# First norm in blocks of a whole chunk, and q and k heads of a tile squared and rooted together

**Profiler page.** How to read it: one execution, slowest core, us unless ns; L and a number is a source line. 1 busy time by engine, 2 the same in 40 slices (tenths; PEclk the granted TensorE clock), 3 DMA queues, 4 the chain that set the end, 5 groups by cost and what they waited for, 6 DMA issues and landing times.

```text
span 1125.8 us, 20274 instructions; the slowest of 8 cores (1114.8 to 1125.8 us)
## 1 busy us (share of the span) xinstructions
PE 955.0 (85%) x7138; PEld 465.8 (41%) x7138; DVE 397.0 (35%) x747; ACT 433.3 (38%) x713; POOL 227.7 (20%) x302
## 2 busy tenths in 40 slices
PE   0358788888578779797698888999999999999998
PEld 0224334345344334344343344444444444444453
DVE  2665565654222652535235443222211222111111
ACT  2245666565345666677835552111111111000000
POOL 2225344534513232221042330000000000000000
PEclk9979889999689989898888999999999999999999
DMA  9885423122957457572984122454422220531311
GB/s 280 299 261 143 113 80 109 47 76 78 88 119 144 100 118 134 127 117 32 198 260 150 75 85 38 94 94 85 84 39 38 38 39 1 187 129 59 132 57 56
DMA packets 59475, 123.93 MB, mean 110 GB/s; under 512 B 21104, under 2 KB 33904, under 8 KB 55280
## 3 DMA queue, kind: packets, MB, share of 16 engines
q1 hardware_dynamic: 51600, 82.15, 24.2%
q0 software_dynamic: 7200, 36.29, 18.5%
q10 hardware_dynamic: 576, 4.19, 1.2%
HBM read 122.98 MB, written 26.33 MB: 133 GB/s over the span
## 4 chain that ended last, share of the span: by engine, by line
PE 54%; ACT 13%; SPq 9%; DVE 8%; issue 8%; DMA 4%; POOL 3%; ACTq 1%; DVEq 0%; POOLq 0%
PE ps L1317 54%; SPq L414 9%; DVE arena L1062 2%; POOL arena L633 2%; ACT arena L727 1%; DVE arena L925 1%; ACT arena L847 1%; ACT arena L673 1%; DMA arena<-xt 1%; DMA arena<-w_qk 1%; ACT arena L787 1%; ACT arena L691 1%; DMA arena<-w_ada 1%; ACT arena L736 1%; DVE arena L1229 1%
## 5 line engine op out<-in xcount | busy, mean ns | idle before, releaser
L1317 PE MATMUL ps<-arena 128*128 128x512 bf16 (+6 forms) x6802 | 935.1, 308 | 147.8 <-DVE arena L943 28.7
L1317 PEld LDWEIGHTS ps<-arena 128*128 128x128 bf16 (+1 forms) x6802 | 445.7, 101 | 629.4 <-issue 281.0
L787 ACT ACTIVATE arena<-ps 128x1024 bf16<-128x1024 f32 (+1 forms) x160 | 139.4, 893 | 86.0 <-PE ps L1317 84.4
L1243 DVE TENSOR_TENSOR arena<-ps,arena 128x512 bf16<-128x512 f32 (+1 forms) x110 | 63.9, 596 | 241.5 <-PE ps L1317 223.3
L859 ACT ACTIVATE arena<-ps 128x512 f32<-128x512 f32 (+1 forms) x110 | 57.2, 521 | 232.3 <-PE ps L1317 231.5
L1309 DVE SCALAR_TENSOR_TENSOR arena<-ps,arena 128x512 f32<-128x512 f32 x32 | 23.9, 751 | 127.7 <-PE ps L1317 117.6
L576 POOL DMA_DIRECT2D arena<-w_gu x11 | 5.8, 532 | 240.6 <-PE ps L1317 240.2
L633 POOL TENSOR_TENSOR arena<-arena 128x512 f32<-128x512 f32 x28 | 36.5, 1304 | 86.0 <-ACT arena L831 84.1
L507 POOL TENSOR_TENSOR arena<-arena 128x512 f32<-128x512 f32 (+1 forms) x34 | 35.4, 1042 | 84.3 <-ACT arena L739 84.3
L482 POOL TENSOR_TENSOR arena<-arena 128x512 f32<-128x512 f32 (+1 forms) x17 | 24.9, 1467 | 68.9 <-ACT arena L673 68.9
L1062 DVE TENSOR_REDUCE arena<-arena 128x8 f32<-128x512 f32 (+1 forms) x34 | 23.2, 683 | 34.2 <-ACT arena L727 34.2
(11 more groups left out here) (125 smaller groups left out, 515.8 us busy)
## 6 DMA issues: line engine op xcount, KB each, us to landing
arena<-xt SPq DMA_DIRECT2D x32, 512.0 KB, 9.7
arena<-w_gu POOLq DMA_DIRECT2D x11, 1024.0 KB, 9.2
arena<-arena SPq DMA_DIRECT2D x256, 33.8 KB, 3.9
arena<-w_ada POOLq DMA_DIRECT2D x16, 512.0 KB, 6.9
x_scratch<-arena SPq DMA_DIRECT2D x16, 512.0 KB, 4.6
arena<-x_scratch SPq DMA_DIRECT2D x16, 512.0 KB, 7.2
yp<-arena SPq DMA_DIRECT2D x32, 256.0 KB, 2.0
arena<-w_ada ACTq DMA_DIRECT2D x4, 1024.0 KB, 15.5
```

Of the source, the lines that this page charges most:

```text
L787: e.activation(out=PT[n % 3][:, 0:w], in_=bank(pair(n), 1024)[:, 0:w], func=AF.Exp).then_inc(*sig("pt", n))
L1243: e.tensor_tensor(out=hid(f, ci), in0=bank(bank_of("up", f, ci))[:, 0:n], in1=sil[k % 2][:, 0:n], op=ALU.mult).then_inc(*sig("hid", f, ci))
L1317: return e.matmul(out=out, lhsT=lhsT, rhs=rhs, start=start, stop=stop, skip_group_check=True)
```

**Timings so far.**

| | before |
|---|---|
| time, median of 3 runs | 1125.09 us (1120.99 to 1127.11) |
| profiled execution: its own time / span of its slowest core | 1127.35 us / 1125.8 us |
| spans of the eight cores | 1114.8 to 1125.8 us |
| TensorE busy, share of the span | 955.0 us, 85% |
| VectorE / ScalarE / GpSimd busy | 397.0 / 433.3 / 227.7 us |
| mean granted TensorE clock, slowest core | 0.944 of 2.4 GHz |
| DMA | 123.93 MB, mean 110 GB/s |

**Task.**

```python
def _rmsnorm(x, g):
    y = x * lax.rsqrt(jnp.mean(x * x, axis=-1, keepdims=True) + EPS)
    return y * g

def _mixer_inputs(x, shift, scale, norm1_g, w_in, b_f, q_norm_g, k_norm_g):
    h = _rmsnorm(x, norm1_g) * (1 + scale) + shift     # x: 2048 prompt rows (and 64 sample rows) x 1024 per core
    z = h @ w_in                                       # 1024 x 2568
    u_a, u_g, q, k, v, f = split(z)                    # 512 | 512 | 512 | 512 | 512 | 8
    u = u_a * jax.nn.sigmoid(u_g)
    q = _rmsnorm(q.reshape(b, t, 8, 64), q_norm_g)     # each head of 64 by itself
    k = _rmsnorm(k.reshape(b, t, 8, 64), k_norm_g)
    logf = jax.nn.log_sigmoid(f + b_f)
    return u, q, k, v, logf
# then: causal conv and attention, output projection, second norm, SwiGLU, down projection
```

**Modification.** The first norm keeps squares and trees tile by tile, but puts the tree's result of four tiles side by side in one 128x512 buffer. One matmul of ones sums the chunk over partitions, and one pair of logarithm and exponential takes all 512 roots. Multiply and shift go block by block of channels, 128x512 over the whole chunk: VectorE does all eight multiplies and three shifts, ScalarE five shifts, each at a listed place between the head operations of steps 4 to 7. Squares are put in steps 0 to 3 (4 and 5 for chunk 0), the sum in step 4 (6 for chunk 0). For the heads, one square covers q and k (128x1024 from both banks), one reduction makes all 16 sums, and one pair of functions all 16 roots; GpSimd spreads k and then q after that. The copy of the previous tile's keys moves ahead of taking out k and q. x is loaded by whole chunks: chunks 1 and 3 in one buffer of 16 KB, chunk 2 in the unused part of the memory of qT, and squares lie in the half-idle operand buffer hT. The sample rows keep their own form. The diff, cut to its core:

```diff
-    xring = [z((8, 128), F32) for _ in range(3)]
-    sqx = z((8, 128), F32)
+    xodd = z((4, 8, 128), F32)
...
+    xeven = qT32[:, :, 512:1024]
+    xS = xodd.rearrange("p i k t -> p (i k t)")[:, 0:512].rearrange("p (a b) -> p a b", a=8)
...
+        if t == 16:
+            return xS
+        return xeven[:, :, 128 * (t % 4):128 * (t % 4) + 128] if t // 4 == 2 else xodd[:, t % 4]
+
+    def xblock(j, k):
+
+        return xeven[:, k].rearrange("p (i t) -> p i t", i=4) if j == 2 else xodd[:, :, k, :]
+
+    def sqbuf(t):
+
+        half = hT[t // 4 % 2].rearrange("p a b -> p (a b)").bitcast(F32)[:, 1024 * (t % 2):1024 * (t % 2) + 1024]
+        return half.rearrange("p (a b) -> p a b", a=8) if t < 16 else half[:, 0:512].rearrange("p (a b) -> p a b", a=8)
...
-    def steps_of(j):
-
-        return ((3, 4, 6, 7), (3, 5, 6, 7), (4, 6, 7, 7)) if j == 0 else ((0, 2, 4, 5), (1, 3, 4, 5), (2, 4, 5, 6))
+    def squares_at(j):
+
+        return (4, 4, 5, 5) if j == 0 else (0, 1, 2, 3)
+
+    def sum_at(j):
+
+        return 6 if j == 0 else 4
+
+    MULT = [{(6, "root"): (0, 1), (6, "heads"): (2,), (7, "root"): (3, 4, 5), (7, "heads"): (6, 7)}] + 3 * [
+        {(4, "root"): (0, 1), (4, "heads"): (2,), (5, "root"): (3, 4), (5, "heads"): (5,), (6, "root"): (6, 7)}]
+    SHIFT_DVE = [{(6, "heads"): (1,), (7, "root"): (3,), (7, "heads"): (5,)}] + 3 * [
+        {(5, "root"): (1,), (6, "root"): (3,), (6, "heads"): (5,)}]
+    SHIFT_ACT = [{(7, "first"): (0, 2), (7, "mid"): (4,), (7, "end"): (6, 7)}] + 3 * [
+        {(5, "first"): (0,), (5, "mid"): (2,), (6, "first"): (4,), (6, "end"): (6,), (7, "first"): (7,)}]
...
-            if t >= 7:
-                e.wait_ge(*at("h_lo", t - 3))
-                e.wait_ge(*at("h_hi", t - 3))
-            e.dma_start(out=xbuf(t), in_=I["xt"][t] if t < 16 else I["xst"]).then_inc(
...
+            e.dma_start(out=xbuf(t), in_=I["xt"][t] if t < 16 else I["xst"]).then_inc(*sig(f"xp{t % 4}", t, by=16))
...
-        load_x(5)
+        for t in range(4, 8):
+            load_x(t)
...
+            if j in (1, 3):
+                e.wait_ge(*at("h_lo", j, 7 if j > 0 else 6))
+                e.wait_ge(*at("h_hi", j, 5 if 0 < j < 4 else 7))
+                for t in tiles_of[3] if j == 1 else (16,):
                     load_x(t)
...
+                if j == 0 and c == 1:
+                    e.wait_ge(*at("xsq", 7))
+                    for t in tiles_of[2]:
+                        load_x(t)
...
+            v = sqbuf(t)
+            e.wait_ge(*at("xsq", t))
+            e.tensor_tensor(out=v[:, 0:4], in0=v[:, 0:4], in1=v[:, 4:8], op=ALU.add).then_inc(*sig("pool.t4", t))
+            e.wait_ge(*at("pool.t4", t))
+            e.tensor_tensor(out=v[:, 0:2], in0=v[:, 0:2], in1=v[:, 2:4], op=ALU.add).then_inc(*sig("pool.t2", t))
+            e.wait_ge(*at("pool.t2", t))
+            if t == 4:
+                e.wait_ge(*at("xr", 3))
+            elif t > 4 and t % 4 == 0:
+                e.wait_ge(*at(*(("xn", t // 4 - 1, 7))))
+            out = v[:, 0] if t < 4 else acc1[:, 128 * (t % 4):128 * (t % 4) + R]
+            e.tensor_tensor(out=out, in0=v[:, 0], in1=v[:, 1], op=ALU.add).then_inc(*sig("pool.tree", t))
...
+            e.wait_ge(*at("qk_act.rstd", i))
+            if i > 0:
...
+            for qk in (1, 0):
...
-            gain(1)
-            gain(0)
...
+            e.wait_ge(*at(f"xp{t % 4}", t))
+            if t in (2, 3):
+                e.wait_ge(*at("ns", t - 2))
+            elif t % 4 >= 2:
+                e.wait_ge(*at("pool.tree", t - 2))
+            elif t >= 8:
+                e.wait_ge(*at("v_ps", 4 * (t // 4 - 1) - 1))
+            e.activation(out=sqbuf(t), in_=xbuf(t), func=AF.Square).then_inc(*sig("xsq", t))
...
+        def root1(j):
+            n = chunks[j][1]
+            e.wait_ge(*at("ns1", j))
+            e.activation(out=acc1[:, 0:n], in_=bank(7)[:, 0:n], func=AF.Ln, scale=1.0 / D, bias=eps_t).then_inc(
+                *sig("rstd_act.ln1", j))
+            e.wait_ge(*at("rstd_act.ln1", j))
+            e.activation(out=acc1[:, 0:n], in_=acc1[:, 0:n], func=AF.Exp, scale=-0.5).then_inc(*sig("rstd_act.r1", j))
+
+        def shift_act(j, s, slot):
+            for k in SHIFT_ACT[j].get((s, slot), ()) if j < 3 else ():
+                e.wait_ge(*at("xn", j + 1, k))
+                e.activation(out=hT[(j + 1) % 2][:, k].rearrange("p (i t) -> p i t", i=4), in_=xblock(j + 1, k),
+                             func=AF.Identity, scale=A1[:, k, 0:1], bias=B1[:, k, 0:1]).then_inc(*sig("h_lo", j + 1, k))
...
-        def head_square(i, qk):
+        def head_squares(i):
             R = rows(i)
-            e.wait_ge(*at(("q_ps", "k_ps")[qk], i))
+            e.wait_ge(*at("k_ps", i))
+            e.wait_ge(*at("q_ps", i))
             if i > 0:
-                e.wait_ge(*at("qk_dve.ss", i - 1, qk))
-            e.activation(out=sqk[0:R, 512 * qk:512 * qk + 512], in_=bank(2 * (i % 2) + qk)[0:R], func=AF.Square).then_inc(
-                *sig("qk_act.sq", i, qk))
-
-        def head_root(i, qk):
+                e.wait_ge(*at("qk_dve.ss", i - 1))
+            e.activation(out=sqk[0:R], in_=bank(2 * (i % 2), 1024)[0:R], func=AF.Square).then_inc(*sig("qk_act.sq", i))
+
+        def head_roots(i):
             R = rows(i)
-            h8 = slice(8 * qk, 8 * qk + 8)
-            e.wait_ge(*at("qk_dve.ss", i, qk))
+            e.wait_ge(*at("qk_dve.ss", i))
             if i > 0:
-                e.wait_ge(*at("pool.G", i - 1, qk))
-            e.activation(out=nst[0:R, 1, h8], in_=nst[0:R, 0, h8], func=AF.Ln, scale=1.0 / HD, bias=eps_t[0:R]).then_inc(
-                *sig("qk_act.ln", i, qk))
-            e.wait_ge(*at("qk_act.ln", i, qk))
-            e.activation(out=nst[0:R, 2, h8], in_=nst[0:R, 1, h8], func=AF.Exp, scale=-0.5).then_inc(
-                *sig("qk_act.rstd", i, qk))
+                e.wait_ge(*at("pool.G", i - 1, 0))
+            e.activation(out=nst[0:R, 1], in_=nst[0:R, 0], func=AF.Ln, scale=1.0 / HD, bias=eps_t[0:R]).then_inc(
+                *sig("qk_act.ln", i))
...
                 elif s - 4 < len(tiles_of[j]):
                     i = tiles_of[j][s - 4]
                     R = rows(i)
-                    head_square(i, 1)
-                    head_root(i, 1)
-                    head_square(i, 0)
-                    head_root(i, 0)
+                    shift_act(j, s, "first")
+                    head_squares(i)
+                    shift_act(j, s, "mid")
+                    head_roots(i)
+                    if s == sum_at(j) and nxt:
+                        root1(j + 1)
...
                         heads_q(i - 1)
+                    shift_act(j, s, "end")
...
+        def multiply(j, s, slot):
+            for k in MULT[j].get((s, slot), ()) if j < 3 else ():
+                if k == 0:
+                    e.wait_ge(*at("rstd_act.r1", j + 1))
+                x = xblock(j + 1, k)
+                e.tensor_tensor(out=x, in0=x, in1=acc1.rearrange("p (i t) -> p i t", i=4), op=ALU.mult).then_inc(
+                    *sig("xn", j + 1, k))
+
+        def shift_dve(j, s, slot):
+            for k in SHIFT_DVE[j].get((s, slot), ()) if j < 3 else ():
+                e.wait_ge(*at("xn", j + 1, k))
+                e.tensor_scalar(out=hT[(j + 1) % 2][:, k].rearrange("p (i t) -> p i t", i=4), in0=xblock(j + 1, k),
+                                scalar1=A1[:, k, 0:1], scalar2=B1[:, k, 0:1], op0=ALU.mult, op1=ALU.add).then_inc(
...
+        def samples_norm():
+            e.wait_ge(*at("rstd_act.r1", 4))
+            e.tensor_tensor(out=xS, in0=xS, in1=acc1[:, 0:64].unsqueeze(1).to_broadcast([128, 8, 64]),
+                            op=ALU.mult).then_inc(*sig("xr", 16))
+            e.wait_ge(*at("xr", 16))
+            e.tensor_tensor(out=by_stream(xS), in0=by_stream(xS), in1=bc_tok(A1), op=ALU.mult).then_inc(*sig("h_hi.s"))
+            e.wait_ge(*at("h_hi.s"))
+            e.tensor_tensor(out=by_stream(hT[0][:, :, 0:64]), in0=by_stream(xS), in1=bc_tok(B1), op=ALU.add).then_inc(
+                *sig("h_hi", 4, 7))
 
...
-                    for qk in (1, 0):
-                        e.wait_ge(*at("qk_act.sq", i, qk))
-                        if i > 0:
-                            e.wait_ge(*at("qk_act.ln", i - 1, qk))
-                        e.tensor_reduce(out=nst[0:R, 0, 8 * qk:8 * qk + 8],
-                                        in_=sqk[0:R, 512 * qk:512 * qk + 512].rearrange("p (h d) -> p h d", h=NH),
-                                        axis=AX.X, op=ALU.add).then_inc(*sig("qk_dve.ss", i, qk))
+                    e.wait_ge(*at("qk_act.sq", i))
+                    if i > 0:
+                        e.wait_ge(*at("qk_act.ln", i - 1))
+                    e.tensor_reduce(out=nst[0:R, 0], in_=sqk[0:R].rearrange("p (h d) -> p h d", h=2 * NH),
+                                    axis=AX.X, op=ALU.add).then_inc(*sig("qk_dve.ss", i))
+                    multiply(j, s, "root")
+                    shift_dve(j, s, "root")
```

(154 more changed lines are left out.)

5 lines of the change are left out of this document (removed).

**Effect.** The edit saved 1.1% of the run time.

| | before | changed |
|---|---|---|
| median | 1125.32 us | 1113.68 us |
| ratio, 95% interval | | 0.989 (0.9869 to 0.9911) |
| profiled span, slowest core | 1125.8 us | 1112.1 us |
| spans of the eight cores | 1114.8 to 1125.8 us | 1103.4 to 1112.1 us |

The median before takes in one execution more than the three of the first table.

What follows compares the result with a forecast made beforehand. Busy TensorE was taken to pace the later stages, and chunk 3 to bound the mixing gain. Chunks 1 and 2 give 11 and 8 us, chunk 0 0 to 2, chunks 3 and 4 lose 1 to 2: about 18 net, 1107 us (1095 to 1121).

Steps and rivals of the forecast that it cites:

- the norm in blocks frees TensorE in chunks 1 and 2: Mixing stage: fewer, larger norm operations bring chunks 1 and 2 to about 44 us each, giving 11 and 8 us.
- chunks 3 and 4 lose 1 to 2 us for the longer turn of each tile: Mixing stage, chunks 3 and 4: gains start only after both roots, so each tile's turn lengthens, costing 1 to 2 us.
- Small stalls, mainly in the step of the sum: Mixing stage: a finished q tile takes about 7 us after q's end; TensorE needs it some 8 us after.
- The feared other outcome: Mixing stage: TensorE stalls over 1.5 us in each of 17 tiles, about 26 us, giving about 1133 us; slower: chance 0.07.
- The stages behind pass it on whole: Stages after mixing: a busy TensorE paces them, so they shift by the mixing stage's whole change, about 18 us net.
- gains 0 to 2 us: Mixing stage, chunk 0: gains only 0 to 2 us, since its blocks are pressed into its last two steps.

**Why the prediction's direction and range were right and its sum was not.**

The prediction said 1107 us (1095 to 1121), faster, with 19 us gained in chunks 1 and 2. The kernel took 1113.68 us. Direction and range held; one step of the sum failed and two terms were mis-sized. That the result is only 6.6 us from the forecast is in part luck: chunks 1 and 2 gave 6 us more than forecast, and 1.6 us more came before chunk 0, while chunks 3 and 4 and the stages behind took back some 14 us that the sum did not have.

- **Main cause of the gain: the norm in blocks frees TensorE in chunks 1 and 2.** This held, and its term was too small. It was forecast at 11 and 8 us and measured at 12.1 and 12.9 (56.5 to 44.4 and 54.9 to 42.0 us). The forecast end, about 44 us each, was near; the starting values (55 and 52 us) were read from stretches cut 6 to 10 us after the chunks' true starts, with 270 and 254 matmuls where the chunks have 270 and 271. TensorE's idle time in the two chunks fell from 9.1 and 10.1 us to 1.4 and 1.3, and its busy time by 4.4 and 4.2 us, as the granted clock rose from 0.89 and 0.94 to 0.93 and 1.00 and 8 and 5 matmuls fell away. What had held TensorE before, 18.9 us in the two chunks, were the copy of v on ScalarE (6.7 us), the norm's trees on GpSimd (6.4), the gated product (4.4) and the copy of the keys (1.4); 2.6 us of waits are left. Blocks without joint heads gave 10.1 and 10.0 us of it (1105.19 us in total, with the sample rows loaded early); joint heads without blocks left the time at 1126.12 us beside 1126.98. Whether the larger operations or the new places of squares and sums in the steps free TensorE was not tested.
- **The step that failed: "chunks 3 and 4 lose 1 to 2 us for the longer turn of each tile".** Chunk 3 lost 11.8 us (40.6 to 52.4; 10.4 on average over the cores), and not for the turn, the path from TensorE's q and k of a tile through square, sum, root and gain to free banks: TensorE waited 8.6 us once, and had 3.3 us more busy time at a granted clock of 0.90 instead of 1.00. The cause was the load of the 64 sample rows, a line of the diff that the prediction passed over. Loading by whole chunks put it behind the stores of tile 11 and two loads of zero rows; it went out at 208.4 us instead of 202.7, when chunk 3 had already begun, and ScalarE stood 9.1 us in front of the square, with the sigmoids behind it. With the load moved ahead of those stores alone, the kernel took 1104.71 us (ratio 0.9798) and chunk 3 40.5 us. With the load left late and the square moved from step 0 to step 3, it took 1102.64 us (0.9793) and chunk 3 40.6 us. So about 10 us of the gain was lost to the order of ScalarE's program, not to the memory. The longer turn itself cost chunk 3 nothing (40.5 us with it, 40.6 without) and chunk 4 about 1 us: there TensorE's wait before the transposes went from 3.2 to 4.2 us.
- ScalarE did not pass the instruction that waited: for all of the 9.1 us the sigmoid's input was ready (TensorE had finished it at 207.3 us, and ScalarE stood until 216.9). The Trainium skill, "Perfetto Trace Analysis", section "Tensor Engine Instruction (MATMUL, LD_WEIGHTS)", states that VectorE, ScalarE and GpSimd take their instructions strictly in order; for ScalarE the trace agrees.
- **"Small stalls, mainly in the step of the sum": right.** TensorE waited 1.3 us once in each of chunks 1 and 2, at the end of the step with the norm's sum. The feared other outcome, a stall of over 1.5 us in each of 17 tiles and 1133 us, did not come about. In chunk 2 the turn from the start of the squares to q taken out took 8.4 us in the step of the sum and 7.2 us two steps later, close to the forecast 7 and to the 8 us that TensorE was said to leave it.
- **"The stages behind pass it on whole": mis-sized.** Averaged over the cores, the mixing stage ended 15.9 us earlier, the span by 11.8. The stretch up to the second norm grew from 287.4 to 291.4 us. Much of it belongs to the joint heads: they alone made it 290.6, blocks alone 288.0. These are single executions; by the average spans of several, the loss behind the mixing stage was 3.1 us with joint heads alone, 1.6 with blocks alone and 2.9 to 3.1 with both. Some 2 us of it can be seen: the first copy for the convolution, which stands behind the stores of the last keys and values, is issued 16.2 to 17.5 us after the last transposes with joint heads, 15.2 with blocks alone and 14.4 before. That the last tile has no step behind it to hide the longer turn is the likely reason, not a tested one. What the rest is was not settled.
- **Chunk 0, "gains 0 to 2 us": right in total.** It took 37.5 us against 37.6 on the two profiled cores, 36.8 against 37.2 on average. Its end got worse, as it presses the blocks into two steps: the wait for the last shift grew from 4.6 to 7.1 us.

Sum on the averages over the cores: chunk 1 began 2.0 us earlier (1.6 of it before chunk 0, which the forecast did not have), chunks 1 and 2 gained 12.1 and 13.4, chunk 3 lost 10.4 and chunk 4 about 1.2 up to its last transposes. That is the 15.9 us by which the mixing stage ended earlier; less 4.0 behind it, it is 11.9. The medians moved by 11.6.

**What to carry to other kernels.**

When loads are regrouped, look up for each of them what now stands ahead of it in its queue, and what stands behind its first reader on the reader's engine: a load of 256 KB that nobody waited for took 10 us of a 22 us gain because one in-order engine met it a few steps too early. There are two cheap repairs, the load earlier or the reader later, and either sufficed. A stretch that does none of the work in question, as chunk 3 here, is a good bound for the gain, but it must be looked at in the new order too.

**What the runs showed of the hardware.**

- Blocks of 512 columns do not pay alike on every engine. ScalarE's shift took 482 ns for 128 columns and 812 ns for 512. Neighbouring pieces overlap a little, so busy time is the fairer measure: 16 pieces were busy for 6.6 us before, and five blocks, as much as 20 pieces, for 4.0 us in chunk 2; 20 pieces would have been busy for 8.3 (an estimate from the 16). VectorE's multiply gained nothing: 1534 ns for a tile of 1024 columns before, 805 ns for 512 columns after, 6.1 us in chunk 2 both times. Its durations vary: of the eight multiplies the median took 694 ns and the longest 1394. The multiply of the kernel before (busy us, mean ns, idle before):

```profile
L925 DVE TENSOR_TENSOR arena<-arena 128x1024 f32<-128x1024 f32 x4 | 6.1, 1534 | 2.0 <-ACT arena L684 2.0
```

  And the changed kernel in chunk 2:

```profile
L959 DVE TENSOR_TENSOR arena<-arena 128x512 f32<-128x512 f32 x8 | 6.1, 805 | 2.2 <-ACT arena L724 2.2
...
L729 ACT ACTIVATE arena<-arena 128x512 bf16<-128x512 f32 x5 | 4.0, 812 | 1.1 <-DVE arena L959 1.1
L965 DVE TENSOR_SCALAR arena<-arena 128x512 bf16<-128x512 f32 x3 | 3.2, 1062 | 0.0
```

  The Trainium skill, "VectorE: DVE Perf Modes", section "The TRN2 errata — SBUF-src ops pay a fixed extra latency per instruction", states that VectorE and ScalarE pay a fixed cost per instruction, which tiles of 512 elements or more spread out. ScalarE's two durations agree in kind: by them an estimate of 372 ns of each is fixed (482 less 128 times 330/384 ns). VectorE's multiply shows no such gain here, as its pieces were 1024 columns long already.
- The granted clock fell after an idle stretch. In chunk 3 it was 1.00 (2.4 GHz) throughout before and with either repair. In the changed kernel TensorE stood idle from 212.0 to 220.6 us; from 220.5 to 224 us, at work again, it was granted 0.50 (1.2 GHz), and 1.00 from 227 us on. The mean of the chunk was 0.90, and the same matmuls were busy for 3.3 us more.
- The sample rows landed in 3.1 us when issued ahead of the zero rows, and in 8.4 and 9.3 us behind them, for the same 256 KB.
